# Final RMSNorm of a two-layer trunk: the second tile's last 512 columns in two pieces, weights multiplied ahead of the inverse root, row factor applied last

**Profile.** How to read it: one execution, slowest core, us unless ns; L and a number is a source line. 1 busy time by engine, 2 the same in 40 slices (tenths; PEclk the granted TensorE clock), 3 DMA queues, 4 the chain that set the end, 5 groups by cost and what they waited for, 6 DMA issues and landing times.

```text
span 998.1 us, 16112 instructions
## 1 busy us (share of the span) xinstructions
PE 984.3 (99%) x5553; PEld 832.7 (83%) x5553; DVE 854.5 (86%) x1400; ACT 515.9 (52%) x728; POOL 370.8 (37%) x577
## 2 busy tenths in 40 slices
PE   9999999999999999999999999999999999999996
PEld 7788878899978888888877888888998788888885
DVE  6898999889879888996789978997998888787865
ACT  5444344585754444444555444445856454444453
POOL 6888999910137888980008600001002000000000
PEclk9999999999999999999999999999999999999999
DMA  9766556533546846464635565645344664655541
GB/s 291 218 210 209 169 171 207 169 128 128 183 158 201 262 151 227 155 223 169 211 127 177 195 217 168 210 168 169 128 169 139 199 210 165 214 179 199 200 159 43
DMA packets 143600, 181.63 MB, mean 182 GB/s; under 512 B 18432, under 2 KB 125632, under 8 KB 143552
## 3 DMA queue, kind: packets, MB, share of 16 engines
q1 hardware_dynamic: 142312, 179.65, 54.2%
q10 hardware_dynamic: 1240, 1.36, 0.4%
HBM read 179.93 MB, written 1.05 MB: 181 GB/s over the span
## 4 chain that ended last, share of the span: by engine, by line
PE 90%; DVE 6%; issue 2%; ACT 1%; DMA 0%; POOL 0%; POOLq 0%; DVEq 0%
PE ps L1539 29%; PE ps L1541 28%; PE ps L1540 28%; DVE hTf L930 2%; DVE wL L829 2%; PE ps L1554 2%; PE ps L1826 1%; PE ps L1792 1%; ACT wH L447 0%; PE ps L1856 0%; PE ps L1850 0%; PE ps L1836 0%; DVE uL L856 0%; DMA ctmp<-in_ffn_norm_dram 0%; DVE xres L870 0%
## 5 line engine op out<-in xcount | busy, mean ns | idle before, releaser
L829 DVE TENSOR_TENSOR wL<-raw,wH 128x1024 fp32r<-128x1024 f32 x334 | 421.6, 1308 | 23.9 <-ACT wH L447 22.8
L447 ACT ACTIVATE wH<-raw 128x1024 fp32r<-128x1024 f32 x334 | 334.1, 1050 | 81.9 <-PE ps L1541 80.4
L1539 PE MATMUL ps<-wH,uH 128*128 128x512 f32 x832 | 326.4, 392 | 1.7 <-DVE wL L829 1.2
L1541 PE MATMUL ps<-wH,uL 128*128 128x512 f32 x832 | 324.0, 389 | 0.0
L1540 PE MATMUL ps<-wL,uH 128*128 128x512 f32 x832 | 323.9, 389 | 0.0
L930 DVE STREAM_TRANSPOSE hTf<-bufB 32x128 f32<-32x128 f32 x640 | 193.8, 303 | 9.5
L1539 PEld LDWEIGHTS ps<-wH,uH 128*128 128x128 f32 x832 | 156.2, 188 | 36.7 <-DVE uL L856 3.0
L1541 PEld LDWEIGHTS ps<-wH,uL 128*128 128x128 f32 x832 | 156.2, 188 | 32.9
L1540 PEld LDWEIGHTS ps<-wL,uH 128*128 128x128 f32 x832 | 156.3, 188 | 31.4
L1539 PE MATMUL ps<-wH,hTH 128*128 128x512 f32 x352 | 138.2, 393 | 0.8 <-DVE wL L829 0.8
L1541 PE MATMUL ps<-wH,hTL 128*128 128x512 f32 x352 | 137.1, 390 | 0.0
(11 more groups left out here) (198 smaller groups left out, 1065.9 us busy)
## 6 DMA issues: line engine op xcount, KB each, us to landing
raw<-in_ffn_w_down_dram SPq DMA_DIRECT2D x88, 512.0 KB, 4.0
raw<-in_ffn_w_gate_dram SPq DMA_DIRECT2D x86, 512.0 KB, 4.0
raw<-in_ffn_w_up_dram SPq DMA_DIRECT2D x86, 512.0 KB, 5.0
raw<-in_w_in_dram SPq DMA_DIRECT2D x32, 512.0 KB, 4.4
raw<-in_w_out_dram SPq DMA_DIRECT2D x16, 512.0 KB, 3.8
raw<-in_ple_w_gate_dram SPq DMA_DIRECT2D x16, 512.0 KB, 4.1
raw<-in_glu_w_dram SPq DMA_DIRECT2D x4, 512.0 KB, 3.7
raw<-in_ple_w_proj_dram SPq DMA_DIRECT2D x4, 512.0 KB, 3.8
```

What stands on the lines that cost most here:

```text
L447: nc.scalar.activation(wH[:, slot, w], raw[:, slot, w], ACT.Copy).then_inc(wh_done, 1)
L829: nc.vector.tensor_tensor(wL[:, slot, w], raw[:, slot, w], wH[:, slot, w].bitcast(F32), ALU.subtract).then_inc((wl_half, wl_done)[a], 1)
L1539: mul(o, sH, vH, start=start, stop=False)
L1541: return mul(o, sL, vH, start=False, stop=stop)
```

**Old kernel.**

| | us |
|---|---|
| median of 3 runs | 1000.47 |
| lowest to highest | 999.67 to 1000.62 |
| span of the profiled execution | 998.1 |
| what lies between that span and the median | 2.37 |

**Computes.**

```python
def rmsnorm(x, g):
    xf = x.astype(jnp.float32)
    xf = xf * lax.rsqrt(jnp.mean(xf * xf, axis=-1, keepdims=True) + EPS)
    return (xf * g.astype(jnp.float32)).astype(x.dtype)
...
for i in range(DEPTH):
    ...
    gate = jax.nn.sigmoid(rmsnorm(h, ple_norm[i]) @ ple_w_gate[i])
    h = h + (p[i] @ ple_w_proj[i]) * gate
return rmsnorm(h, final_norm)
```

**Patch.**

- The last layer's work on the residual goes by five pieces, `PIECES`: three of 512 columns as before, and the last 512 columns of tile 1 as two of 256. `last_gate`, `last_gated`, `last_added` and `last_squares` take a piece. `ssqf` has five columns. DVE adds three sums for tile 1 where it added two.
- The product of `xres` and the final weights is made ahead of the power for all columns. POOL does tile 0, in two instructions of 128x512, each as soon as its piece of `xres` is ready and ahead of POOL's sums and power (`fin_w`). DVE does tile 1 in two instructions of 128x512: columns 0 to 511 before the last gated pieces and columns 512 to 1023 after them (`fin_x`).
- The row factor comes last, by one instruction per engine and tile. In tile 0, ACT takes 512 columns and DVE 512. In tile 1, ACT takes 320 and DVE 704 (`FIN_ACT`). DVE's instruction is now a TENSOR_SCALAR with one tensor input, in place.
- On DVE `last_mean` stands ahead of `finish(0)`. On ACT `finish(0)` stands behind all squares. SP issues the DMA of tile 0's columns 0 to 511, which ACT's queue issued before.

```diff
--- before.py
+++ after.py
@@ -94,6 +94,8 @@
 E_BANKS = ((6, 7, 2, 3), (6, 7, 3, 5))
 EA = (0, 2)
 STAT = (256, 0)
+PIECES = ((0, 0, 512), (0, 512, 1024), (1, 0, 512), (1, 512, 768), (1, 768, 1024))
+FIN_ACT = (512, 320)
 TURNED = (2, 3, 7)
 EI_EARLY = (1,)
 EI_CHUNKS = (6, 7, 8, 9)
@@ -132,7 +134,7 @@
         ident = sb("ident", [P, P])
         ones = sb("ones", [P, P])
         ssq = sb("ssq", [P, NT])
-        ssqf = sb("ssqf", [P, 4])
+        ssqf = sb("ssqf", [P, 5])
         ms = sb("ms", [P, NT])
         rs = sb("rs", [P, NT])
         ms_y = sb("ms_y", [P, 2, NT])
@@ -242,7 +244,7 @@
         glu_h0, th2_done, yy_done = sem("glu_h0"), sem("th2_done"), sem("yy_done")
         pp_done, gate_done, gx_done = sem("pp_done"), sem("gate_done"), sem("gx_done")
         pool_link, dve_link, fin_done, passed = sem("pool_link"), sem("dve_link"), sem("fin_done"), sem("passed")
-        fin_x, fin_ms, fin_act, last_half = sem("fin_x"), sem("fin_ms"), sem("fin_act"), sem("last_half")
+        fin_w, fin_x, fin_ms, fin_act, last_half = sem("fin_w"), sem("fin_x"), sem("fin_ms"), sem("fin_act"), sem("last_half")
 
         PER_SLOT = UNITS // SLOTS
         FFN_BASE = (U_FFN1, U_FFN2)
@@ -419,9 +421,11 @@
 
             sp.wait_ge(x_ready, DEPTH * 16 + 12)
             sp.dma_start(regT[:, 0:D], final_norm.partition_broadcast(P)).then_inc(fin_ld, 16)
+            sp.wait_ge(fin_act, 1)
+            sp.dma_start(out[0, 0:P, 0:FIN_ACT[0]], pp[:, 0, 0:FIN_ACT[0]]).then_inc(stored, 16)
             for t in range(NT):
                 sp.wait_ge(fin_done, t + 1)
-                sp.dma_start(out[0, t * P:(t + 1) * P, 512:1024], pp[:, t, 512:1024]).then_inc(stored, 16)
+                sp.dma_start(out[0, t * P:(t + 1) * P, FIN_ACT[t]:D], pp[:, t, FIN_ACT[t]:D]).then_inc(stored, 16)
             sp.wait_ge(stored, 16 * 4)
 
 
@@ -461,12 +465,14 @@
                 nc.scalar.activation(bufB[:, :], xres[:, t, :], ACT.Square,
                                      accum_out=ssq[:, t:t + 1]).then_inc(ssq_done, 1)
 
-            def last_squares(q):
-
-                act.wait_ge(x_ready, DEPTH * 16 + 16 + q + 1)
-                squared = (vv[:, 0:2, 2:SEQ + 2], vv[:, 2:4, 2:SEQ + 2], hTf[:], tg[:, 0, :].rearrange("p (i n) -> p i n", i=2))[q]
-                nc.scalar.activation(squared, xres[:, q // 2, (q % 2) * 512:(q % 2) * 512 + 512].rearrange("p (i n) -> p i n", i=2),
-                                     ACT.Square, scale=1.0 / 32, accum_out=ssqf[:, q:q + 1]).then_inc(ssq_done, 1)
+            def last_squares(n):
+
+                t, lo, hi = PIECES[n]
+                act.wait_ge(x_ready, DEPTH * 16 + 16 + n + 1)
+                squared = (vv[:, 0:2, 2:SEQ + 2], vv[:, 2:4, 2:SEQ + 2], hTf[:], tg[:, 0, 0:256], tg[:, 0, 256:512])[n]
+                x_n = xres[:, t, lo:hi]
+                nc.scalar.activation(squared, x_n.rearrange("p (i n) -> p i n", i=2) if hi - lo == 512 else x_n,
+                                     ACT.Square, scale=1.0 / 32, accum_out=ssqf[:, n:n + 1]).then_inc(ssq_done, 1)
 
             def norm_H(l, m, q):
 
@@ -729,6 +735,15 @@
                 split_at(l, U_GATE + 3)
                 act.wait_ge(rs_done, rs_at(l, 3))
 
+                def last_gate(n):
+
+                    t, lo, hi = PIECES[n]
+                    if n == 3:
+                        act.wait_ge(wt_used, used(l, U_GATE + 3))
+                        act.wait_ge(gx_done, l * 4 + 2)
+                    nc.scalar.activation(bufB[:, lo:hi], ps[:, ACC[3], lo - 512:hi - 512], ACT.Tanh,
+                                         scale=rs[:, t:t + 1]).then_inc(gate_done, 1)
+
                 def gate(q):
                     if q == 0:
                         act.wait_ge(acc_t0, l * 5 + 5)
@@ -761,10 +776,12 @@
                     gate(2)
                     last_squares(0)
                     last_squares(1)
-                    gate(3)
+                    last_gate(3)
+                    last_gate(4)
                     last_squares(2)
+                    last_squares(3)
+                    last_squares(4)
                     finish(0)
-                    last_squares(3)
                     finish(1)
 
             def first_norm():
@@ -794,10 +811,12 @@
             def finish(t):
 
                 act.wait_ge(rs_done, 3 * DEPTH + (t + 1))
-                act.wait_ge(fin_x, t + 1)
-                nc.scalar.activation(pp[:, t, 0:512], pp[:, t, 0:512], ACT.Copy, scale=rs[:, t:t + 1]).then_inc(fin_act, 1)
-                act.wait_ge(fin_act, t + 1)
-                act.dma_start(out[0, t * P:(t + 1) * P, 0:512], pp[:, t, 0:512]).then_inc(stored, 16)
+                act.wait_ge((fin_w, fin_x)[t], 1)
+                at = pp[:, t, 0:FIN_ACT[t]]
+                nc.scalar.activation(at, at, ACT.Copy, scale=rs[:, t:t + 1]).then_inc(fin_act, 1)
+                if t == 1:
+                    act.wait_ge(fin_act, 2)
+                    act.dma_start(out[0, P:2 * P, 0:FIN_ACT[1]], at).then_inc(stored, 16)
 
             first_norm()
             for l in range(DEPTH):
@@ -1208,37 +1227,55 @@
                     gained(n, 0, 3)
                     rest(n, 0, 3)
                 else:
+                    def last_gated(n):
+
+                        t, lo, hi = PIECES[n]
+                        dve.wait_ge(pp_done, l * 4 + 4)
+                        dve.wait_ge(gate_done, l * 4 + n + 1)
+                        nc.vector.scalar_tensor_tensor(pp[:, t, lo:hi], bufB[:, lo:hi], 1.0, pp[:, t, lo:hi],
+                                                       ALU.add, ALU.mult).then_inc(gx_done, 1)
+
+                    def last_added(n):
+
+                        t, lo, hi = PIECES[n]
+                        dve.wait_ge(gx_done, l * 4 + n + 1)
+                        nc.vector.tensor_tensor(xres[:, t, lo:hi], xres[:, t, lo:hi], pp[:, t, lo:hi],
+                                                ALU.add).then_inc(x_ready, 1)
+
                     for q in range(3):
                         gated(q)
                         added(q)
-                    weighted(0)
-                    weighted(1)
-                    gated(3)
-                    added(3)
+                    weighted(0, 512, 3)
+                    last_gated(3)
+                    last_gated(4)
+                    last_added(3)
+                    last_added(4)
+                    weighted(512, 1024, 5)
+                    last_mean()
                     finish(0)
-                    last_mean()
                     finish(1)
 
-            def weighted(t):
-
-                if t == 0:
-                    dve.wait_ge(fin_ld, 16)
-                dve.wait_ge(x_ready, DEPTH * 16 + 16 + 2 * t + 1)
-                nc.vector.tensor_tensor(pp[:, t, 0:512], xres[:, t, 0:512], regT[:, 0:512], ALU.mult).then_inc(fin_x, 1)
+            def weighted(lo, hi, added):
+
+                dve.wait_ge(fin_ld, 16)
+                dve.wait_ge(x_ready, DEPTH * 16 + 16 + added)
+                nc.vector.tensor_tensor(pp[:, 1, lo:hi], xres[:, 1, lo:hi], regT[:, lo:hi], ALU.mult).then_inc(fin_x, 1)
 
             def last_mean():
 
                 dve.wait_ge(ssq_done, 8 * DEPTH + 3)
                 nc.vector.tensor_scalar(ms[:, 1:2], ssqf[:, 2:3], 1.0, EPS, ALU.mult, ALU.add).then_inc(fin_ms, 1)
-                dve.wait_ge(fin_ms, 1)
-                dve.wait_ge(ssq_done, 8 * DEPTH + 4)
-                nc.vector.tensor_tensor(ms[:, 1:2], ms[:, 1:2], ssqf[:, 3:4], ALU.add).then_inc(fin_ms, 1)
+                for n in (3, 4):
+                    dve.wait_ge(fin_ms, n - 2)
+                    dve.wait_ge(ssq_done, 8 * DEPTH + n + 1)
+                    nc.vector.tensor_tensor(ms[:, 1:2], ms[:, 1:2], ssqf[:, n:n + 1], ALU.add).then_inc(fin_ms, 1)
 
             def finish(t):
 
                 dve.wait_ge(rs_done, 3 * DEPTH + (t + 1))
-                nc.vector.scalar_tensor_tensor(pp[:, t, 512:1024], xres[:, t, 512:1024], rs[:, t:t + 1], regT[:, 512:1024],
-                                               ALU.mult, ALU.mult).then_inc(fin_done, 1)
+                dve.wait_ge((fin_w, fin_x)[t], 2)
+                at = pp[:, t, FIN_ACT[t]:D]
+                nc.vector.tensor_scalar(at, at, rs[:, t:t + 1], None, ALU.mult).then_inc(fin_done, 1)
 
             def first_norm():
                 dve.wait_ge(pvt0_done, 1)
@@ -1519,12 +1556,17 @@
                     spread_steps(l + 1)
                     setup_E(l + 1)
                 inv_rms(l, 3)
+            pool.wait_ge(fin_ld, 16)
+            for n in range(2):
+                t, lo, hi = PIECES[n]
+                pool.wait_ge(x_ready, DEPTH * 16 + 16 + n + 1)
+                g.tensor_tensor(pp[:, t, lo:hi], xres[:, t, lo:hi], regT[:, lo:hi], ALU.mult).then_inc(fin_w, 1)
             pool.wait_ge(ssq_done, 8 * DEPTH + 1)
             link(g.tensor_scalar(ms[:, 0:1], ssqf[:, 0:1], 1.0, EPS, ALU.mult, ALU.add))
             pool.wait_ge(ssq_done, 8 * DEPTH + 2)
```

(2 more changed lines are left out.)

**Predicted.** PE's matmuls fill 984.3 of 998.1 us, and one chain from the last Tanh sets the end. 998.1 + 1.14 gives 999.2, and with 2.37 for the median 1001.6 us; range 1000.0 to 1002.5.

**Outcome.** The edit hardly moved the run time (+0.15%).

The changed kernel takes 1001.58 us (median of 21 runs, 1001.27 to 1002.26). The kernel before, run beside it, takes 1000.18. The ratio is 1.0015, with a 95% interval from 1.0009 to 1.0021. So it is slower by 1.4 us between the medians, 1.5 by the ratio. That is less than the 0.2% that I had set as the bound for a measurable change, but the interval over so many runs lies clear of 1.

The account below looks back on a forecast made before the run.

Parts of the forecast that it names:

- the shift: At the kernel's end: the last scaling ends at 996.04 instead of 994.90, 1.14 us later.
- Steps 1 to 3: Tanh, gated product, addition and squares of the last 512 columns in pieces: additions end 0.2 us earlier, last sum at 992.97.
- Step 4: Last power on POOL, beside DVE's `finish(0)`: 0.70 us taken, the middle of bounds 0.55 and 0.88.
- Step 5: Tile 1's last scaling: 0.55 us for ACT's 320 columns and 0.55 for DVE's 704, upper bound 0.95.
- Step 6: POOL's two tile 0 products hold DVE about 1.05 us each; the first small gated product slips 1.33 us.
- Step 7: Output queues and waits at the end: costed at nothing, up to 0.3 us if tile 0's transfer still moves.
- Rival (a): POOL's products don't hold DVE at the end: 0.3 us gained or 0.4 lost, 1000.2 to 1000.9, chance 0.20.
- Rival (b): Longer holds at DVE's additions, 1.5 us per product instead of 1.05: 1002.5 to 1003.2, chance 0.08.
- Rival (c): Piece-wise work in the tail gains nothing: adds 0.3 us, giving 1001.9, chance 0.10.
- steps 2 and 3: Last 512 columns in pieces: gated products and additions gain 0.2 us; squares to sum take 0.6 instead of 0.82.

Follow-up runs that it names:

- e1: The changed kernel with POOL's two products covering one column each instead of 512; 1000.15 us against 1000.10 for the kernel before, ratio 0.9999.
- e8: The changed kernel with DVE's scaling of tile 0 ahead of the three small sums; one run, 1001.93 us.
- e3: The changed kernel with POOL's products removed and tile 0's weights on DVE as before; 1000.71 us against 1000.10 for the kernel before, ratio 1.0005.
- e4: The changed kernel with tile 1's row factor split 512 to 512 between ACT and DVE; 1001.21 us against 1000.10 for the kernel before, ratio 1.0014.
- e2: The kernel before with POOL's two 128x512 products added, into a spare tile nobody reads; 1001.76 us against 1000.10, ratio 1.0018.
- e6: From e3: weights and split as before the change, tile 1's sums on POOL, DVE idle beside the last power; 999.94 us against 1000.16, ratio 0.9999.
- e5: From e3: tile 1's three sums on POOL, DVE's tile 0 fused product ahead of the last weights; 999.91 us against 1000.16, ratio 0.9999.

**Why the prediction was right.**

The predicted median was 1001.6 and the measured one is 1001.58. The agreement to 0.02 is luck: the shift was put at 1.14 us, where the medians show 1.40 and the end in the trace 1.53. The median of the kernel before had been 1000.47 in the first three runs and was 1000.18 over 21, and those 0.29 us hide the 0.26 that the shift lacked. The mechanism and its place were right. Point by point:

- Steps 1 to 3, the pieces: right. Two small Tanh take 0.84 us. Without POOL's products the first small gated product starts 0.57 us after the Tanh (predicted 0.56), and the additions end at 2.03 (predicted 2.01). The three sums end at 3.28 (predicted 3.19) in e1, and at 3.33 in the kernel before. So of the 0.18 us that the pieces gain up to the additions, 0.05 are left at the power.
- Step 4, the power: 0.74 (0.70 taken between 0.55 and 0.88). The reason is the wait for DVE, as e8 shows. My upper bound, 0.88, was a single value read beside two tensor inputs, and in that case e3 has 1.00.
- Step 5, the scaling: 0.59 for 704 columns (0.55 taken). The Trainium skill (VectorE: DVE Perf Modes, The perf-mode tier table) says that a float32 `tensor_scalar` in SBUF runs at twice the rate of `tensor_tensor`, and the trace agrees: the slope is half of a product's (e4). My estimate of 0.53 from that page was 0.06 short.
- Step 6, the holds: this is the term that was too small. POOL's products run for 1.16 and 1.14 us after the DVE instruction ends (988.37 to 989.53, 990.69 to 991.83), where I took 1.05. The next product with the weights also started 0.11 us after the addition and not 0.04. Together the first small product starts 2.16 us after the Tanh and not 1.89. These 0.27 us, with 0.04 each from the power, the sums and the scaling, are the 0.39 that the sum lacked. The same run of POOL is 1.13 to 1.16 in e2, too. Why it was 0.94 for the one that ended at 403.03 (DVE's instruction ended at 402.09) isn't settled.
- Step 7, the queues: right. From the last scaling's end to the span's end there are 3.29 us, against 3.20 before. e1 to e8 have 2.93 to 3.28 there, so it isn't shown that tile 0's later output costs anything.
- Rival (a) said that without holds 0.3 us would be gained. e1 measures that case, and its gain is 0.02. The pieces gave 0.18 and the scaling 0.16, but the power, beside DVE's `finish(0)`, took back 0.19. (The 0.3 had been summed with a power of 0.55, though step 4 took 0.70.) The product with the weights and the three sums behind it took 0.13: from the additions' end to the sums' end there are 1.25 us, against 1.12 before. e6 does reach 0.31, by leaving DVE idle beside the power and moving the sums.
- Rival (b) needed holds of 1.5 us. The longest was 1.16.
- Rival (c) said that steps 2 and 3 gain nothing. Its cause, that the fixed part of each small instruction eats the overlap, doesn't hold: the additions end 0.18 earlier in e1. Its size came out nearly right for this order on DVE, since only 0.05 are left at the sums' end. In e6 the power starts 3.10 us after the Tanh instead of 3.41, so with the sums on POOL the pieces do pay.

So the change loses about 1.4 us for one reason. Work was taken from DVE, which had time for it between 989.56 and 990.84, and given to POOL, which looked free but runs in turns with DVE. With POOL's products cut to one column (e1) the time is that of the kernel before, and with them undone (e3) it can't be told from it. No version beats the kernel before by more than the runs can tell: e5 and e6 are 0.25 and 0.22 us under it, with intervals of 0.9 us either way.

**What to carry to other kernels.**

An engine that shows as idle isn't free if it contends with a busy one. Before work goes to POOL, find a row where POOL works beside the same kind of DVE instruction and charge DVE for nearly POOL's whole run: here 1.00 us for a run of 1.16, and 0.42 for one of 0.60. A hidden hold costs nothing only if the held engine has a gap there, so count the gaps just ahead of the path that sets the end. The same holds the other way: beside a one-column power on the last chain, DVE should have none of the instructions that hold POOL.

**What the runs showed of the hardware that I had not expected.**

- POOL's one-column instructions wait until the running DVE instruction ends, if that one has two SBUF inputs or is the TENSOR_SCALAR of the next point. A sum or product of one column then ends about 0.05 us later (993.22 against 993.17 in the changed kernel, line 1567), and the power 0.40 to 0.42 later. The power took 0.55 us with DVE idle, 0.74 beside a TENSOR_SCALAR of 512 columns, and 0.88 and 1.00 beside instructions with two SBUF inputs. With one of DVE's two inputs in PSUM one pair shows no such wait: in the kernel before, a power of two columns takes 0.71 us at 477.31 beside such a product, and 0.70 at 509.91 with DVE idle.
- The TENSOR_SCALAR with one tensor input is among the instructions that POOL waits for (e8 against the changed kernel: 0.55 and 0.74). Whether a POOL product also holds such an instruction was not tried.
- In turn, one-column instructions of POOL don't delay DVE visibly (e1: 0.69 us beside them), while 256 columns add 0.42 us and 512 add 0.95 to 1.00.
- Not every DVE instruction is held. In the kernel before, 16 transposes with one input take 5.05 us beside four POOL products of 128x512, of which this is one, and 5.05 us with POOL idle:

```profile
395.78 5.05 DVE L930 STREAM_TRANSPOSE hTf<-bufB 32x128 f32<-32x128 f32 x16
...
399.91 1.08 POOL L1306 TENSOR_TENSOR regT<-cosT,sinT 128x512 f32<-128x512 f32 x1
...
793.20 5.05 DVE L930 STREAM_TRANSPOSE hTf<-bufB 32x128 f32<-32x128 f32 x16
```

- Nor is the hold a matter of both engines working on one tile. Here both read `xres`, but in the earlier trace rows they work on different tiles and the additional time is the same, 0.88 to 1.09 us.
